# Second feed-forward's up projection: 38 of 44 tiles computed as pairs by seven block products

**Trace summary.** The page is one execution under the profiler, slowest core; times in us unless marked ns, Lnnn a source line. Parts: engine busy times, 40 slices in busy tenths (PEclk is TensorE's granted clock), DMA queues, the critical chain, the costliest instruction groups (busy, mean ns, idle before and its releaser), DMA issues.

```text
span 1744.4 us, 20224 instructions
## 1 busy us (share of the span) xinstructions
PE 1692.4 (97%) x7819; PEld 1338.3 (77%) x7819; DVE 938.5 (54%) x1632; ACT 694.4 (40%) x1211; POOL 219.1 (13%) x171
## 2 busy tenths in 40 slices
PE   8989999999999999999999999999999999999998
PEld 5658788667888878887788777766887888887887
DVE  5465566454463333347655778855543655556334
ACT  4243344753323322234554666652333422223224
POOL 3253100002000000002000255521101100000000
PEclk9999999999999999999999999999999999999998
DMA  7243202122333222232221111124221233232221
GB/s 205 69 137 113 81 25 74 54 96 92 116 97 97 97 97 97 97 97 77 81 73 49 37 61 61 60 73 149 92 73 35 87 97 98 97 98 97 94 97 49
DMA packets 122368, 151.60 MB, mean 87 GB/s; under 512 B 8827, under 2 KB 110609, under 8 KB 121890
## 3 DMA queue, kind: packets, MB, share of 16 engines
q1 hardware_dynamic: 119986, 140.19, 25.2%
q0 software_dynamic: 2288, 10.12, 1.7%
HBM read 144.31 MB, written 6.00 MB: 86 GB/s over the span
## 4 chain that ended last, share of the span: by engine, by line
PE 87%; DVE 6%; ACT 2%; issue 2%; DMA 1%; POOL 1%; SPq 0%; DVEq 0%; ACTq 0%; POOLq 0%
PE bank L2002 49%; PE bank L2036 16%; PE bank L1264 2%; PE bank L2261 2%; PE bank L2381 2%; PE bank L2258 1%; PE bank L1215 1%; PE bank L2353 1%; PE bank L777 1%; PE bank L1127 1%; PE bank L1698 1%; PE bank L1132 1%; DMA ring<-in_w_in 1%; PE bank L2136 1%; PE bank L1244 1%
## 5 line engine op out<-in xcount | busy, mean ns | idle before, releaser
L2002 PE MATMUL bank<-act_high,w_high 128*128 128x512 f32 x1360 | 548.9, 404 | 8.0 <-DVE w_low L670 2.2
L2002 PE MATMUL bank<-act_high,w_low 128*128 128x512 f32 x1360 | 530.9, 390 | 0.0
L2002 PE MATMUL bank<-act_low,w_high 128*128 128x512 f32 x1360 | 530.2, 390 | 0.0
L646 ACT ACTIVATE w_high<-ring 128x1024 fp32r<-128x1024 f32 x222 | 234.4, 1057 | 672.2 <-PE bank L2002 457.6
L670 DVE TENSOR_TENSOR w_low<-ring,w_high 128x1024 fp32r<-128x1024 f32 x203 | 255.8, 1261 | 220.7 <-ACT w_high L646 220.7
L2002 PEld LDWEIGHTS bank<-act_high,w_high 128*128 128x128 f32 x1360 | 256.0, 188 | 71.8 <-issue 14.7
L2002 PEld LDWEIGHTS bank<-act_high,w_low 128*128 128x128 f32 x1360 | 255.4, 188 | 55.0
L2002 PEld LDWEIGHTS bank<-act_low,w_high 128*128 128x128 f32 x1360 | 256.2, 188 | 52.9 <-issue 4.4
L2036 PE MATMUL bank<-act_high,w_high 128*128 128x512 f32 x416 | 162.1, 390 | 2.4 <-DVE arena L3317 1.2
L2036 PE MATMUL bank<-act_high,w_low 128*128 128x512 f32 x416 | 161.8, 389 | 0.0
L2036 PE MATMUL bank<-act_low,w_high 128*128 128x512 f32 x416 | 161.8, 389 | 0.0
(11 more groups left out here) (374 smaller groups left out, 2148.4 us busy)
## 6 DMA issues: line engine op xcount, KB each, us to landing
ring<-in_ffn_w SPq DMA_DIRECT2D x32, 1024.0 KB, 5.3
ring<-in_w_in SPq DMA_DIRECT2D x28, 1024.0 KB, 5.3
ring<-in_w_up SPq DMA_DIRECT2D x22, 1024.0 KB, 5.1
ring<-in_w_down SPq DMA_DIRECT2D x11, 1024.0 KB, 5.1
ring<-in_w_mem_kv SPq DMA_DIRECT2D x8, 1024.0 KB, 5.6
ring<-in_cmp_w SPq DMA_DIRECT2D x4, 1024.0 KB, 7.8
ring<-in_w_out SPq DMA_DIRECT2D x4, 1024.0 KB, 5.8
ring<-in_w_mix_out SPq DMA_DIRECT2D x4, 1024.0 KB, 5.4
```

The lines of the kernel that those rows point to most:

```text
L646: nc.scalar.activation(part(w_high, name), raw_part(name), ACT.Copy).then_inc(w_rounded, 1)
L2002: last = nc.tensor.matmul(b[0:rows, :], w[:, k, 0:rows], a, start=k == 0 and n == 0, stop=k == KT - 1 and n == 2)
```

**Timings so far.**

| | before |
|---|---|
| time, median of 3 runs | 1744.93 us |
| profiled execution, time / span | 1746.18 / 1744.4 us |
| TensorE busy | 1692.4 us (97%) |
| VectorE busy | 938.5 us (54%) |
| ScalarE busy | 694.4 us (40%) |
| GpSimd busy | 219.1 us (13%) |
| chain that ended last, share of TensorE | 87% |
| of it, the matmuls of the feature tiles (L2002) | 49% |

**Computes.**

```python
def rms_norm_2(x, g):
    xf = x.astype(jnp.float32)
    y = xf * lax.rsqrt(jnp.mean(xf * xf, axis=-1, keepdims=True) + NORM_EPS) * g.astype(jnp.float32)
    return y.astype(x.dtype)

def conv_ffn(n, w_up, conv_w, conv_b, w_down):
    S = n.shape[1]
    u, g = jnp.split(n @ w_up, 2, axis=-1)
    pad = CONV_WIDTH // 2
    gp = jnp.pad(g, ((0, 0), (pad, pad), (0, 0)))
    gc = sum(gp[:, j:j + S] * conv_w[j] for j in range(CONV_WIDTH)) + conv_b
    return (jax.nn.silu(gc) * u) @ w_down
...
        n = rms_norm_2(h, norm_ffn[l])
        h = h + conv_ffn(n, w_up[l], conv_w[l], conv_b[l], w_down[l])
```

**Modification.** The first six tiles (`g` 0 to 3, `u` 0 and 1) stay as they were. The other 38 become 19 pairs. A pair is the product of a 256 x 1024 block of weights and the 1024 x 512 tokens; both are cut in two along each axis, and the four blocks of the result come from seven products of 128 x 512 by 512 x 256 blocks (Strassen's scheme in Winograd's form) instead of eight. Each product is 4 slices x 3 passes, 12 matmuls over 256 tokens. So a pair takes 84 matmuls over 256 tokens where it took 48 over 512.

The tokens are normed ahead (gain and `rb`), summed into four blocks by GpSimd, and their seven blocks split into high and low parts once. For each pair GpSimd makes four sums of weight blocks and two of the seven low parts (each 128x512), VectorE the other five; ScalarE rounds seven. The results are joined by VectorE: one addition of 128x256, `right_corner` (128x512 and 128x256), `left_corner` (128x256), `cross_corners` (128x512), each with one operand in PSUM. ScalarE copies one product out and makes the first tap of the convolution; two taps stay on VectorE, and the gating product is one operation of 128x1024 for each two pairs. The parts of the weights lie in four buffers of 128x512, so that a block is split at most four products ahead.

```diff
@@ GpSimd
+            def row_sums(n, first):
+                pool = nc.gpsimd
+                one, two = packed(sum_tmp[0][n % 2]), packed(sum_tmp[1][n % 2])
+                if first:
+                    slot_ready(eng, fast_load(n))
...
+                    pool.tensor_tensor(one, row_block(n, 1, 0), row_block(n, 1, 1), ALU.add).then_inc(row_sum, 1)
+                    eng.wait_ge(row_sum, sum_at[n, S1_T1] + 1)
+                    pool.tensor_tensor(two, one, row_block(n, 0, 0), ALU.subtract).then_inc(row_sum, 1)
+                else:
+                    pool.tensor_tensor(row_block(n, 1, 0), row_block(n, 0, 0), row_block(n, 1, 0), ALU.subtract)\
+                        .then_inc(row_sum, 1)
+            def last_row_sum(n):
...
+                nc.gpsimd.tensor_tensor(two, row_block(n, 0, 1), two, ALU.subtract).then_inc(row_sum, 1)
+            def row_low(n, j):
+                name = f"fast{fast_at[n, j]}"
+                eng.wait_ge(w_rounded, w_part_at[name] + 1)
+                nc.gpsimd.tensor_tensor(part(w_low, name), raw_part(name), part(w_high, name).bitcast(F32),
+                                        ALU.subtract).then_inc(pool_low, 1)
+            row_sums(0, True)
...
+            nc.gpsimd.tensor_tensor(t1, token_block(0, 1), token_block(0, 0), ALU.subtract).then_inc(tok_sum, 1)
...
+            for n in range(FAST):
+                if n + 1 < FAST:
+                    row_sums(n + 1, True)
+                row_low(n, A12_B21)
+                last_row_sum(n)
+                if n + 1 < FAST:
+                    row_low(n + 1, A11_B11)
+                    row_sums(n + 1, False)
@@ TensorE
+            def fast_product(q):
+                n, j = fast_order[q]
...
+                if i in on_pool:
+                    eng.wait_ge(pool_low, 2 * n + (1 if j == A11_B11 else 2))
+                else:
+                    eng.wait_ge(w_split, lows_before(i + 1))
+                eng.wait_ge(blk_low, BLOCK_ORDER.index(j) + 1)
...
+                for k in range(4):
+                    for p, (w, a) in enumerate(((high, b_high), (high, b_low), (low, b_high))):
+                        last = nc.tensor.matmul(b[:, at:at + 256], w[:, k, :], a[:, k, :],
+                                                start=k == 0 and p == 0, stop=k == 3 and p == 2)
+                last.then_inc(prod_done, 1)
@@ ScalarE, rounding
+                if name in fast_part:
...
+                    if q >= 4:
+                        eng.wait_ge(prod_done, q - 3)
@@ VectorE
+            def block_low(eng, j):
+                high, low = tok_part(j)
+                eng.wait_ge(blk_high, BLOCK_ORDER.index(j) + 1)
+                nc.vector.tensor_tensor(low, tok_raw(j), high.bitcast(F32), ALU.subtract).then_inc(blk_low, 1)
...
+            for n in range(FAST):
+                s0 = 7 * n
+                low_fast(s0 + 3)
+                if n:
+                    cross_corners(eng, n - 1)
+                if n % 2:
+                    gate_pair(n - 1)
+                low_fast(s0 + 5)
+                if n == 0:
+                    conv2(3)
+                add_first(eng, n)
+                if n % 2 == 0 and n:
+                    conv_tap(n + 2, 1)
+                low_fast(s0 + 6)
+                if n % 2 == 0 and n:
+                    conv_tap(n + 2, 2)
+                right_corner(eng, n)
+                low_fast(s0 + 7)
+                if n % 2 == 0 and n:
+                    conv_tap(n + 3, 1)
+                left_corner(eng, n)
+                low_fast(s0 + 9)
+                if n % 2 == 0 and n:
+                    conv_tap(n + 3, 2)
```

More of the change, by code:

```diff
@@ L184, in two_blocks @@
         arena = sb("arena", 32 * S)
+        with nc.sbuf_tensor("blocks_r", [P, 12 * S], F32R) as blocks_r:
+            pass
         strips = sb("strips", 4 * S)
@@ L293, in two_blocks @@
         sb_o = sem("sb_o")
+        gained = sem("gained")
+        tok_sum = sem("tok_sum")
+        blk_high = sem("blk_high")
+        blk_low = sem("blk_low")
+        row_sum = sem("row_sum")
+        pool_low = sem("pool_low")
+        prod_done = sem("prod_done")
+        pair_first = sem("pair_first")
+        pair_sum = sem("pair_sum")
+        pair_mid = sem("pair_mid")
+        pair_left = sem("pair_left")
+        pair_cross = sem("pair_cross")
+        conv_first = sem("conv_first")
+        pair_out = sem("pair_out")
         own = {"act": [0, act_own], "dve": [0, dve_own], "pool": [0, pool_own]}
@@ L399, in slot_ready, with fast_load, product_done @@
             eng.wait_ge(slot_in[i % SLOTS], 16 * sum(parts_of[j] for j in range(i % SLOTS, i + 1, SLOTS)))
+        FAST = 19
+        S2_T2, A11_B11, S3_T3, S1_T1, A12_B21, A22_T4, S4_B22 = range(7)
+        fast_order = [(n, j) for n in range(FAST) for j in range(7)]
+        fast_at = {x: i for i, x in enumerate(fast_order)}
+        def fast_load(n):
+            return f"u2_{1 + n // 2}" if n % 2 == 0 else f"g2_{2 + n // 2}"
+        def product_done(eng, n, j):
+            eng.wait_ge(prod_done, fast_at[n, j] + 1)
         tiles, tile_at, bank_at = [], {}, {}
@@ L425, in two_blocks, with lows_before @@
         w_parts, w_part_at = [], {}
+        on_pool = set()
+        fast_part = {}
+        def lows_before(i):
+            return sum(j not in on_pool for j in range(i))
         def split(name, load_name, c0, cols=P, last=None):
@@ L430, in split, with split_fast @@
             w_parts.append((load_name, c0, cols, last or name))
-            released[load_at[load_name]] = ("split", len(w_parts))
+            released[load_at[load_name]] = ("split", lows_before(len(w_parts)))
+        def split_fast(q):
+            n, j = fast_order[q]
+            name = f"fast{q}"
+            fast_part[name] = q
+            w_part_at[name] = len(w_parts)
+            if j in (A11_B11, A12_B21):
+                on_pool.add(len(w_parts))
+            w_parts.append((fast_load(n), 0, 64, name))
+            if j == S4_B22:
+                released[load_at[fast_load(n)]] = ("split", lows_before(len(w_parts)))
         for k in range(KT):
@@ L560, in two_blocks @@
             plan(f"memo{m}", "dve")
[L561 to L565, removed]
+        for n, i in (("g2_", 0), ("u2_", 0), ("g2_", 1)):
+            plan(f"{n}{2 * i}", "dve")
+            plan(f"{n}{2 * i + 1}", "dve", f"{n}{i}", True)
         plan_down("d2n")
@@ L579, in two_blocks @@
                 split(f"{n}{m}", f"{load_name}{m // 2}", (m % 2) * P)
[L580 to L583, removed]
+        for n, i in (("g2_", 0), ("u2_", 0), ("g2_", 1)):
+            for j in range(2):
+                split(f"{n}{2 * i + j}", f"{n}{i}", j * P)
+        for q in range(len(fast_order)):
+            split_fast(q)
         split_rows("we", "d2_", 22, "d2n")
@@ L609, in wait_released, with row_block, packed, fast_raw @@
             eng.wait_ge({"tile": tile_filled, "split": w_split, "cmp": cmp_read}[kind], value)
+        sum_tmp = ((tile(prob, 0), tile(prob, 1)), (tile(prob_t, 0), tile(prob_t, 1)))
+        def row_block(n, i, j):
+            return slot(fast_load(n)).rearrange("p (k c) -> p k c", c=256)[:, 4 * j:4 * j + 4, i * P:(i + 1) * P]
+        def packed(x, c=P):
+            return x.rearrange("p (k c) -> p k c", c=c)
+        def fast_raw(n, j):
+            return {S2_T2: packed(sum_tmp[1][n % 2]), A11_B11: row_block(n, 0, 0), S3_T3: row_block(n, 1, 0),
+                    S1_T1: packed(sum_tmp[0][n % 2]), A12_B21: row_block(n, 0, 1), A22_T4: row_block(n, 1, 1),
+                    S4_B22: packed(sum_tmp[1][n % 2])}[j]
         def raw_part(name):
+            if name in fast_part:
+                return fast_raw(*fast_order[fast_part[name]])
             load_name, c0, cols, _ = w_parts[w_part_at[name]]
@@ L620, in two_blocks @@
         part_names = list(w_part_at)
-        in_pairs = [name for name in part_names if name not in LAST_PARTS]
+        in_pairs = [name for name in part_names if name not in LAST_PARTS and name not in fast_part]
+        in_pairs.insert(in_pairs.index("we0"), "")
         pair_at = {name: i for i, name in enumerate(in_pairs)}
@@ L626, in part @@
             cols = min(w_parts[w_part_at[name]][2], P)
+            if name in fast_part:
+                at = (2 * (pair_at["g2_2"] % PAIRS) + fast_part[name]) % 4 * S
+                return packed(buf[:, at:at + S])
             if name in LAST_PARTS:
@@ L630, in part @@
             return buf[:, at:at + KT * cols].rearrange("p (k c) -> p k c", c=cols)
+        sum_order = [(0, S1_T1), (0, S2_T2), (0, S3_T3)]
+        for n in range(FAST):
+            if n + 1 < FAST:
+                sum_order += [(n + 1, S1_T1), (n + 1, S2_T2)]
+            sum_order.append((n, S4_B22))
+            if n + 1 < FAST:
+                sum_order.append((n + 1, S3_T3))
+        sum_at = {x: i for i, x in enumerate(sum_order)}
         next_part = {"act": 0, "pool": 1, "dve": 0}
@@ L639, in round_weights @@
                 slot_ready(eng, w_parts[i][0])
```

(280 more changed lines are left out.)

5 lines of the change are left out of this document (4 added, 1 removed).

**After the run.** Change in run time: +5.0%.

The kernel after took 1832.93 us (median; 1831.63 to 1836.35) beside 1746.2 us for the kernel before (median of four executions, one more than ahead of the prediction): 1.0498 times as long, 95% interval 1.047 to 1.0526, 87 us more.

A forecast was written before the change was run, and what follows sets the result against it. VectorE and GpSimd taking turns at SBUF were to keep TensorE unfed: 11.4 us per pair, 11 us more over 19 pairs, plus some 4 for token blocks; 1745 + 15 = 1760 us, range 1733 to 1785.

The forecast's parts named there:

- TensorE's price: In the pairs: a matmul over 256 tokens costs 0.12 us, so 84 take 9.5 to 10.1 us, saving 0.7 to 1.3.
- That the two engines take turns: In the pairs: VectorE and GpSimd operations reading SBUF alternate; a turn of both lasts 1.5 us.
- What the turns cost: Per pair: six turns 9.0 us plus two VectorE operations 1.2, at least 10.2; expected 11.4, 0.6 more than before.
- Four products of room: In the pairs: each chain of sum, rounding and low part has only four products to run ahead; no separate size.
- Ahead of the pairs: Before the first pair is through: splitting seven token blocks on VectorE, four summed by GpSimd first, adds some 4 us.

**Why the prediction named the right side and missed the size.**

The forecast was slower, 1760 us (1733 to 1785); the kernel took 1833. **The main cause is that VectorE and GpSimd block each other at SBUF, and that TensorE waits for the stretched operations.** With GpSimd filling blocks for about as long instead of reading and summing them, every signal kept, the kernel went from 1833 to 1771.5 us and a pair from 14.3 to 11.25 us, where two tiles before took 10.8. VectorE's operations with two inputs in SBUF shrank from 167 to 102 us over the 19 pairs (five groups: low parts, taps, gating products), 65 us, about what the pairs gained (59).

- *TensorE's price.* The forecast said that a matmul over 256 tokens would cost 0.12 us, since weights had been seen to load 0.11 us apart, and a fed pair about 10.0 us against 10.8 before. Nearly right: with GpSimd's operations cut to 128x16, 413 matmuls filled 50 us, 0.121 us each, and a pair took 10.3 us. The scheme does save 0.5 us a pair when nothing else gets in its way.
- *That the two engines take turns.* Right: a low part of 128x512 that met a sum of GpSimd took up to 1.78 us, beside its fills 0.69. The Trainium skill, SBUF — State Buffer, Who interferes with whom, says that a VectorE instruction with two SBUF inputs contends with a GpSimd instruction that reads SBUF and not with one that only writes it; the runs agree, 1.19 against 0.69 us for the same low part.
- *What the turns cost: the step that failed.* The forecast added up the turns as a load, six of 1.5 us and two more operations, 10.2 us, raised it by a guess to 11.4 us a pair, and so took the busier engine for the limit. A pair took 14.3 us: 2.9 us more, which over 19 pairs is 56 of the 73 us that the forecast was short. Neither engine is full: of the 14.3 us GpSimd works for 8.8 and VectorE, its blocked time included, for 11.2. A turn lost is latency, in a chain from one engine to the next: row sum, rounding, low part, product, join. The chain runs through queues that are served in order. So a low part that takes 1.78 us delays a join; the join delays the first taps on ScalarE, these the next rounding, that GpSimd's low part, and TensorE stands still for 2.38 us. Putting that one rounding ahead of the taps gave 23 us with the sharing, some 10 with fills in its place.
- *Four products of room.* The forecast named this as a reason for waits. Little of it was seen: with three products of room the kernel took 10.5 us more, the pairs 0.45 us each; more room than four was not tried.
- *The length of GpSimd's operations.* Not separated in the forecast. Cutting them to 128x16 gave another 20 us beyond the fills; they became some 0.6 us shorter each, and which of them the gain comes from was not tried.
- *Ahead of the pairs.* Forecast 4 us, measured 9: 6.9 us of waits for VectorE and 2.1 at the lower clock after the first of them. VectorE norms the tokens, splits token blocks and still makes the first tiles' gates, part of it beside GpSimd's sums (four norming operations took 4.81 us beside two of them, 2.73 without); with fills in place of the weights' sums the waits were 4.2 us.
- *Behind the pairs: a term that was missing.* The forecast put nothing there. Measured were 10.35 us without a matmul and 1.9 us at the lower clock afterwards, 12 us, where the kernel before waited 1.2. The down projection's first parts are queued behind the end of the pairs: the last SiLU waits for two taps, then comes a table load, then the roundings, and VectorE makes the weights' low part only behind the last join and gating product.

The chain of that wait, from the timelines of ScalarE and VectorE in the kernel after (the last product was issued by 1681.62):

```profile
1683.69 0.63 ACT L3061 ACTIVATE arena<-arena 128x512 f32<-128x512 f32 x1 [2.20 <-DVE arena L3664]
1684.34 1.28 ACT L3108 ACT_TABLE_LOAD   x1
1685.63 2.19 ACT L1102 ACTIVATE act_high<-arena 128x512 fp32r<-128x512 f32 x4
...
1686.29 2.50 DVE L1108 TENSOR_TENSOR act_low<-arena,act_high 128x512 fp32r<-128x512 f32 x4 [2.64 <-ACT act_high L1102]
1688.71 0.69 DVE L1225 TENSOR_TENSOR arena<-bank,arena 128x512 f32<-128x512 f32 x1
1689.53 1.23 DVE L3675 TENSOR_TENSOR arena<-arena 128x1024 f32<-128x1024 f32 x1
1690.67 2.35 DVE L761 TENSOR_TENSOR w_low<-ring,w_high 128x1024 fp32r<-128x1024 f32 x2
```

None of these is shared with GpSimd, which has ended: with GpSimd's operations cut to 128x16 nearly the same gap was there (last product at 1604.5, first matmul of the down projection at 1614.2 us). Together with the start it eats the gain of the pairs, which is why even that kernel, at 1751.9 us, was no faster than the one before. No run took this wait away; its chain is read from the timeline.

The clock has a part in it too: its mean over the pairs was 0.96 against 1.00 with the fills. A mean of 0.96 between full and half speed means 8% of 272.5 us, some 22 us, at the lower of the two levels (1.2 GHz), where matmuls started 0.21 us apart instead of 0.12 (at 1445 us, after a wait of 2.4 us); were TensorE busy in all of them, that would be about 10 us of the 59, an estimate. The fall follows on waits, and it nearly went when only the rounding was moved and the waits for GpSimd were gone (0.99), so it is counted as a result of the waits and not as a cause beside them.

What stays open: how the 59 us divide into VectorE's and GpSimd's stretched operations, which the fills end together.

**What to carry to other kernels.**

Work moved to an idle GpSimd is not free for VectorE: count the operations of both that read SBUF, and then ask where in the chain each one stands, since a lost turn is paid as latency of everything behind it in a queue, even while both engines have idle time (here a pair took 14.3 us, 2.9 more than forecast from the load). When a scheme saves an eighth of the matmuls but multiplies the steps between engines, price it by its longest chain per unit and by its entry and exit; here an ideal 0.5 us a pair, 10 us in all, was less than the entry and exit (21 us) alone.

**What the runs showed of the hardware that was not expected.**

- Turns are not always taken. At the start of the pairs GpSimd's low part waited through five VectorE operations that followed on each other and took 5.21 us instead of 1.26, while none of the five was stretched; by its end it went on only when VectorE came to an operation that reads PSUM (1417.99 less 1.26 is 1416.73). Elsewhere the two alternated, and both were stretched: at 1555 us a sum took 1.63 us and the low part beside it 1.78. The timelines of GpSimd and VectorE:

```profile
1412.78 5.21 POOL L2177 TENSOR_TENSOR w_low<-ring,w_high 128x512 fp32r<-128x512 f32 x1 [5.70 <-ACT w_high L734]
...
1412.16 3.48 DVE L1170 TENSOR_TENSOR act_low<-arena,act_high 128x1024 fp32r<-128x1024 f32 x3
1415.56 0.68 DVE L761 TENSOR_TENSOR w_low<-prob,w_high 128x512 fp32r<-128x512 f32 x1
1416.16 0.68 DVE L761 TENSOR_TENSOR w_low<-ring,w_high 128x512 fp32r<-128x512 f32 x1
1416.77 0.68 DVE L3633 TENSOR_TENSOR arena<-bank,rb 128x512 f32<-128x512 f32 x1
```

- A float32r matmul over 256 tokens with a weight load of its own costs 0.12 us in a fed stream, 0.54 of the 0.225 us over 512. That is little for one matmul, but not for this change: with half of 0.225 us a pair's 84 matmuls would take 9.5 us, 1.3 less than before; at 0.121 they take 10.2, so about half of what the missing eighth was to save is gone. Whether the doubled weight loads or another fixed cost takes it was not separated.
